# Statistics of x two tiles ahead, folds moved among the x tiles, and the last block's c and q kept on chip for the way back

### Which function is being tuned?

```python
def reference(x, ...):                                   # x: (4, 4096, 1024)
    u = rms_norm(x, norm_in_g)
    pool_x, pool_z, m_x, m_z = split(u @ w_in)           # four times 1024 columns
    y_pool = pool_mixer(pool_x) * silu(pool_z)
    c = silu(centred_depthwise_conv(m_x))                # 5 taps
    q, k, v = headwise(c, w_q), headwise(c, w_k), headwise(m_x, w_v)
    gates = concat(q, k, v) @ w_gates + b_gates
    h = mlstm_forward(q, k, v, gates) + mlstm_backward(q, k, v, gates)   # chunks of 128
    y_m = (norm(h) * mh_norm_w + skip_w * c) * silu(m_z)
    return rms_norm(x + concat(y_pool, y_m) @ w_out, norm_out_g)
```

### What was edited?

The first three x tiles are loaded before the first weight block. Folds 1 to 4 follow x tiles 0, 1 and 2; folds 5 to 7 and their eviction move into block 0. From tile 5 on, the square sum and root of a tile are asked for two tiles ahead, not one. On the way back c and q of tiles 28 to 31 are read where they were made (`CTB[1]`, `QTB[1]`), so three loads of each are gone; loads of x for tiles 31 to 29 stand later in the order. The buffers for c change their numbers, and the semaphore that counted q, values and scores together is split.

```diff
@@ def x_list(tiles):
-        out.append((1.0, ([("xstat", 5)] if x == 5 else []) + [("xn", x)] + ([("xstat", x + 2)] if x < 3 else []) + ([("xdma", x + 3)] if 5 <= x + 3 < 32 else [])))
-        ahead = [("xstat", x + 1)] if 5 <= x < 31 else []
+        out.append((1.0, ([("xstat", 5), ("xstat", 6)] if x == 5 else []) + [("xn", x)] + ([("xstat", x + 2)] if x < 3 else []) + ([("xdma", x + 3)] if 5 <= x + 3 < 32 else [])))
+        ahead = [("xstat", x + 2)] if 5 <= x < 30 else []
@@ def fold_lists(b):
     if b == 0:
-        return [(1.0, [])] + [(0.3, [("bdt", i)]) for i in range(24, 32)]
+        return [(0.3, [("fold", cc)]) for cc in range(5, 8)] + [(0.3, [("foldev",)])] + [(0.3, [("bdt", i)]) for i in range(24, 32)]
@@ def order():
-    steps = [("xdma", 0), ("wmx", 0)] + [("xdma", x) for x in range(1, 5)] + [("wmx", j) for j in range(1, 4)]
+    steps = [("xdma", x) for x in range(3)] + [("wmx", 0), ("xdma", 3), ("xdma", 4)] + [("wmx", j) for j in range(1, 4)]
     steps += [("gdiag",), ("cd", 0), ("cd", 1), ("xstat", 0), ("grow", 0), ("grow", 1)]
-    steps += [s for f in folds[:5] for s in f] + [("xstat", 1), ("wca", 0), ("fold", 0), ("fold", 1)]
+    steps += [s for f in folds[:5] for s in f] + [("xstat", 1), ("fold", 0)]
     for x in range(5):
         steps += [s for _, e in x_list([x]) for s in e]
-        if x == 0:
-            steps += [s for f in folds[5:] for s in f]
-        if x < 3:
-            steps += [("fold", 2 * x + 2), ("fold", 2 * x + 3)]
-    steps += [("foldev",), ("wcd", 1), ("wcp", 2), ("wcp", 3)]
+        steps += {0: [("wca", 0), ("fold", 1), ("fold", 2)], 1: [s for f in folds[5:] for s in f] + [("fold", 3)], 2: [("fold", 4)]}.get(x, [])
+    steps += [("wcd", 1), ("wcp", 2), ("wcp", 3)]
...
-    steps += [("ldx", 30), ("ldx", 29)]
     for T in range(31, 16, -1):
-        steps += ([("ldx", 31)] if T == 29 else []) + [("ldc", T - 1), ("ldqv", T - 1)]
+        steps += {29: [("ldx", 31), ("ldx", 30)], 28: [("ldx", 29)]}.get(T, []) + ([("ldc", T - 1)] if T <= 28 else []) + [("ldqv", T - 1)]
@@ def sp_program(sp, k):      (ldqv)
             sp.after("pe", "B", 0, 31, 1)
             sp.wait_ge("qst1", 32)
-            if T <= 29:
+            if T <= 28:
                 sp.after("pe", "B", 1, T + 2, 1)
-            sp.wait_ge(f"qst{b % 2}", 16 * ((b - 4) // 2 + 1))
-            e.dma_start(out=k.Q3[T % 2][:, :, :], in_=k.Q_s[b - 4, :, ...]...).then_inc(s[f"ldqv{T % 2}"], 16)
+            if T <= 27:
+                sp.wait_ge(f"qst{b % 2}", 16 * ((b - 4) // 2 + 1))
+                e.dma_start(out=k.Q3[T % 2][:, :, :], in_=k.Q_s[b - 4, :, ...]...).then_inc(s[f"ldq{T % 2}"], 16)
@@ def c_of(lane, k, T):
-    if T == 31:
+    if T >= 28:
         lane.after("act", "conv", 7, 7)
-        return k.CTB[1][:, 3, :, :]
+        return k.CTB[1][:, T - 28, :, :]
@@ def qv_of(lane, k, T):
-    lane.wait_ge(f"ldqv{T % 2}", 48 * ((31 - T) // 2 + (1 - T % 2)))
+    lane.wait_ge(f"ldqv{T % 2}", 32 * ((31 - T) // 2 + (1 - T % 2)))
+    if T >= 28:
+        lane.after("dve", "q", 7, 7)
+        return k.QTB[1][:, T - 28, :, :], k.VA3[T % 2], k.ST[T % 2]
+    lane.wait_ge(f"ldq{T % 2}", 16 * ((27 - T) // 2 + 1))
@@ def pool_program(pool, k):      (ym)
             if T <= 29:
                 pool.after("pe", "wo", T + 2, 1)
             else:
-                pool.after("pe", "B", 0, 31, 1)
+                pool.after("pe", "B", 1, T, 1)
```

More of the change, by code:

```diff
@@ L683, in sp_program @@
             b, i = T // 4, T % 4
[L684 to L689, removed]
+            sp.after("pool", "ym", T + 3)
             sp.wait_ge(f"cst{b % 2}", 16 * ((b - 4) // 2 + 1))
-            e.dma_start(out=k.C3[T % 3][:, :, :], in_=k.C_s[b - 4, :, i * 1024:(i + 1) * 1024].rearrange("p (c q) -> p c q", q=128)).then_inc(s[f"ldc{T % 3}"], 16)
+            e.dma_start(out=k.C3[(T - 1) % 3][:, :, :], in_=k.C_s[b - 4, :, i * 1024:(i + 1) * 1024].rearrange("p (c q) -> p c q", q=128)).then_inc(s[f"ldc{(T - 1) % 3}"], 16)
         elif kind == "ldqv":
@@ L696, in sp_program @@
             sp.wait_ge("qst1", 32)
-            if T <= 29:
+            if T <= 28:
                 sp.after("pe", "B", 1, T + 2, 1)
-            sp.wait_ge(f"qst{b % 2}", 16 * ((b - 4) // 2 + 1))
-            e.dma_start(out=k.Q3[T % 2][:, :, :], in_=k.Q_s[b - 4, :, i * 1024:(i + 1) * 1024].rearrange("p (c q) -> p c q", q=128)).then_inc(s[f"ldqv{T % 2}"], 16)
+            if T <= 27:
+                sp.wait_ge(f"qst{b % 2}", 16 * ((b - 4) // 2 + 1))
+                e.dma_start(out=k.Q3[T % 2][:, :, :], in_=k.Q_s[b - 4, :, i * 1024:(i + 1) * 1024].rearrange("p (c q) -> p c q", q=128)).then_inc(s[f"ldq{T % 2}"], 16)
             sp.after("pe", "U", 0, 30, 3)
@@ L713, in sp_program @@
                 sp.after("pe", "U", 1, T + 2, 3)
-            sp.wait_ge(f"ldc{T % 3}", 16 * (ldx_nth(T) - (1 if T % 3 == 1 else 0)))
             e.dma_start_transpose(out=k.CT3[T % 2][:].rearrange("p (c q) -> p c q", q=128),
-                                  in_=k.C3[T % 3][:, :, :].rearrange("p c q -> p (c q)")).then_inc(s[f"ldct{T % 2}"], 16)
+                                  in_=c_of(sp, k, T)[:, :, :].rearrange("p c q -> p (c q)")).then_inc(s[f"ldct{T % 2}"], 16)
         elif kind == "ldh":
@@ L764, in c_of @@
 def c_of(lane, k, T):
-    if T == 31:
+    if T >= 28:
         lane.after("act", "conv", 7, 7)
-        return k.CTB[1][:, 3, :, :]
-    lane.wait_ge(f"ldc{T % 3}", 16 * (ldx_nth(T) - (1 if T % 3 == 1 else 0)))
-    return k.C3[T % 3]
+        return k.CTB[1][:, T - 28, :, :]
+    lane.wait_ge(f"ldc{(T - 1) % 3}", 16 * ((27 - T) // 3 + 1))
+    return k.C3[(T - 1) % 3]
 def qv_of(lane, k, T):
@@ L936, in pool_program @@
             c = c_of(pool, k, T)
-            if T == 31:
+            if T >= 28:
                 pool.wait_ge("cst1", 32)
-            elif T <= 29:
+                pool.after("pe", "S", 0, 31)
+                pool.after("pe", "cT", 31)
+                pool.after("pe", "gate", 7)
+            if T <= 29:
                 pool.wait_ge(f"ldct{T % 2}", 16 * ((31 - T) // 2))
```

### What did one profiled run look like?

One profiled execution on the slowest core, in us unless ns is written; L12 is line 12 of the kernel. 1 busy time (PEld: TensorE's weight loads), 2 busy tenths in 40 slices (PEclk: granted clock), 3 DMA queues, 4 the chain that ended last, 5 costly groups with the idle time before them and its releaser, 6 DMA issues.

```text
span 791.8 us, 16304 instructions; the slowest of 8 cores (783.2 to 791.8 us)
## 1 busy us (share of the span) xinstructions
PE 687.2 (87%) x5260; PEld 431.3 (54%) x5260; DVE 425.2 (54%) x875; ACT 375.4 (47%) x652; POOL 272.7 (34%) x337
## 2 busy tenths in 40 slices
PE   4888899988898798888895789999999999999786
PEld 3544555654455455454574456666665556666352
DVE  4423535242456766757565455455655656455663
ACT  4355645664647667465553243444434443344231
POOL 2523322211206334255252134233333444333362
PEclk8599999999999999999999799999999999999899
DMA  8614879596955934949887962767777556667612
GB/s 240 220 54 101 170 161 164 93 129 122 208 156 140 232 110 125 240 100 155 237 145 127 217 117 53 158 114 166 141 132 164 119 117 128 153 135 127 140 54 80
DMA packets 87186, 113.78 MB, mean 144 GB/s; under 512 B 45552, under 2 KB 59376, under 8 KB 85568
## 3 DMA queue, kind: packets, MB, share of 16 engines
q1 hardware_dynamic: 81136, 101.97, 56.1%
q0 software_dynamic: 5968, 10.76, 11.3%
HBM read 78.73 MB, written 34.88 MB: 143 GB/s over the span
## 4 chain that ended last, share of the span: by engine, by line
PE 46%; DVE 15%; issue 15%; DMA 10%; POOL 8%; ACT 3%; SPq 1%; DVEq 1%; POOLq 0%; ACTq 0%
PE ps_mm L1480 11%; PE ps_mm L1691 8%; PE ps_mm L1648 7%; PE ps_mm L1496 5%; DMA SR_s<-sb_sr 4%; POOL sb_tt L948 4%; DMA sb_ut<-sb_xn 3%; DVE sb_bs L1365 2%; DVE sb_cs L1345 2%; PE ps_bb L1587 2%; DMA sb_st<-SR_s 2%; DVE sb_tt L1385 2%; PE ps_pd L1600 2%; DVE sb_xn L1202 2%; DMA sb_xt<-xl 1%
## 5 line engine op out<-in xcount | busy, mean ns | idle before, releaser
L1480 PE MATMUL ps_mm<-sb_ut,sb_w_mx 128*128 128x512 bf16 (+1 forms) x512 | 123.9, 391 | 4.8 <-DMA sb_ut<-sb_xn 2.5
L1345 DVE SCALAR_TENSOR_TENSOR sb_cs<-sb_cs,sb_gd,ps_pd 128x514 f32<-128x514 f32 x112 | 83.6, 747 | 31.9 <-PE ps_pd L1600 28.0
L1110 ACT ACTIVATE sb_cb<-sb_cs,sb_gd 128x514 bf16<-128x514 f32 x120 | 85.3, 717 | 20.2 <-DVE sb_cs L1345 19.1
L1496 PE MATMUL ps_mm<-sb_mxt,sb_cd 128*128 128x512 bf16 x320 | 79.4, 382 | 8.7 <-DVE sb_sr L1316 6.3
L1480 PEld LDWEIGHTS ps_mm<-sb_ut,sb_w_mx 128*128 128x128 bf16 x512 | 49.8, 100 | 61.6 <-issue 12.8
L948 POOL TENSOR_TENSOR sb_tt<-sb_tt,sb_c 128x1024 f32<-128x1024 f32 x15 | 31.9, 2130 | 129.1 <-DVE sb_tt L1385 129.1
L1055 ACT ACTIVATE sb_mxt<-ps_mm 128x512 bf16<-128x512 f32 (+1 forms) x64 | 37.8, 595 | 75.5 <-PE ps_mm L1480 75.2
L1125 ACT ACTIVATE sb_px<-ps_mm 128x512 bf16<-128x512 f32 x34 | 20.3, 597 | 112.0 <-PE ps_mm L1636 112.0
L1202 DVE SCALAR_TENSOR_TENSOR sb_xn<-sb_xt,sb_ssr,sb_g_in 128x1024 bf16<-128x1024 f32 x32 | 43.4, 1356 | 50.5 <-POOL sb_ssr L844 48.1
L1636 PE MATMUL ps_mm<-sb_w_px,sb_utp 128*128 128x512 bf16 x240 | 61.2, 401 | 6.1 <-DVE sb_oo L1405 3.1
L1691 PE MATMUL ps_mm<-sb_w_out,sb_ym 128*128 128x512 bf16 x256 | 60.4, 379 | 3.6 <-POOL sb_ym L956 3.1
(11 more groups left out here) (176 smaller groups left out, 1325.9 us busy)
## 6 DMA issues: line engine op xcount, KB each, us to landing
sb_xt<-xl SPq DMA_DIRECT2D x32, 512.0 KB, 6.0
sb_oo<-xl SPq DMA_DIRECT2D x16, 512.0 KB, 10.0
out<-sb_oo SPq DMA_DIRECT2D x15, 512.0 KB, 3.8
HF_s<-sb_hf SPq DMA_DIRECT2D x14, 512.0 KB, 8.6
sb_hf<-HF_s SPq DMA_DIRECT2D x14, 512.0 KB, 8.9
VAR_s<-sb_var SPq DMA_DIRECT2D x16, 257.0 KB, 4.0
sb_wst<-w_mx SPq DMA_DIRECT2D x4, 1024.0 KB, 17.7
UT_s<-sb_ut SPq DMA_DIRECT2D x8, 512.0 KB, 5.3
```

The source lines that it names most:

```text
L1110: e.activation(out=k.CB[T % 2][h][:, :, :], in_=k.CS[h][:, :, :], func=AF.Copy, scale=k.GD[:, T - 16, 4 * d + h:4 * d + h + 1]).then_inc(s ...
L1345: op = e.scalar_tensor_tensor(out=k.CS[h][:, :, :], in0=k.CS[h][:, :, :], scalar=scale, in1=k.PD[:, :, 0:257], op0=ALU.mult, op1=ALU.add)
L1480: op = e.matmul(ps[:, 0:n], lhsT=k.WMX[:, cc // 2, kc, (cc % 2) * 128:(cc % 2 + 1) * 128], rhs=k.UT[b % 2][:, kc, 2:2 + n], start=(kc == 0 ...
L1496: op = e.matmul(ps[:], lhsT=k.CD[:, cc * 5 + j, :], rhs=k.MXT[b % 2][:, cc, j:j + 512], start=(j == 0), stop=(j == 4))
```

### How long did it take before?

| what | before |
|---|---|
| time, median of 3 runs | 792.3 us (790.95 to 795.96) |
| profiled execution, its own time | 792.83 us |
| span of its slowest core | 791.8 us |
| TensorE matmul busy | 687.2 us (87%) |
| VectorE busy | 425.2 us (54%) |
| ScalarE busy | 375.4 us (47%) |
| GpSimd busy | 272.7 us (34%) |
| TensorE in 20 to 40 us | 16.25 us busy, granted clock 0.57 |
| TensorE in 400 to 440 us | 29.26 us busy, granted clock 0.91 |
| TensorE in 440 to 480 us | 32.61 us busy, granted clock 0.91 |
| TensorE in 600 to 700 us | 95.03 us busy, granted clock 1.00 |

### What was predicted before the run?

Where the change acts, TensorE was taken to wait for data or run work others wait behind, not to be at its limit. 792.3 - 3 (start and block 0) - 3.7 (turn) = 785.6, so 786 us, between 780 and 792.

### Faster or slower?

The edit saved 1.3% of the run time.

The kernel after takes 782.97 us in the median, against 795.01 us of the kernel before in the same comparison. The ratio is 0.9874 (95% interval 0.9839 to 0.9908), which is about 10 us (0.0126 x 795.01); the two medians differ by 12.0 us. The profiled execution takes 783.55 us, 792.83 us before; its slowest core spans 782.4 us, 791.8 us before.

The account below looks back on a forecast made before the run.

Parts of the forecast that it names:

- 3 us off the start, of which folds in block 0 put back 2 to 2.5 us: Start: earlier x tiles and fewer folds between x tiles 0 and 3 save 3 us; folds 5 to 7 cost 2 to 2.5.
- net of about 3 us for the start and block 0 together: Start and block 0: gain at the start, less folds put back, plus shorter x tile waits, about 3 us off.
- Nothing changes for tile 5; some 2.4 us off one later wait, and tenths off others.: Block 0: tile 5's wait stays; earlier statistics take some 2.4 us off tile 6's 3.13 us wait, tenths off later ones.
- At the turn the score load stops holding TensorE, 3.7 us, and the gain stays.: Turn to the way back: TensorE's 3.71 us score wait goes, 3.7 us off, kept because TensorE is nearly full behind it.
- x, c and q all leave, so the load lands before it is wanted.: Turn: without two x loads, c and q sharing its queues, the score load (16.7 us to land before) lands in time.
- ScalarE stands at a square sum whose x has not landed.: Way to the slower side: ScalarE, in order, holds a projection's eviction, some 2 us for three or four tiles, giving 794 us.

### Why was the prediction right in its direction and short in its size?

The forecast was 786 us, 6.3 us less than before; the measured change is a ratio of 0.9874, about 10 us. The main cause of it is two waits that end: in block 0 of the way forward TensorE no longer waits for the statistics of x, and at the turn to the way back it no longer waits for its first score load. With the statistics two tiles ahead alone the kernel took 0.9917 of its time; with the way back alone 0.9891. The prediction had both waits; its other gain, 3 us from the start, did not come.

**3 us off the start, of which folds in block 0 put back 2 to 2.5 us.** The first term was wrong. It counted folds as the path between x tiles 0 and 3. With the new start alone the kernel took 1.0022 (0.9994 to 1.005) of its time and block 0 ended 2.3 us later. TensorE had less to do there and waited longer, 2.75 us for tile 2 and 3.81 us for tile 4, because VectorE builds the last fold weights (1.90 us) ahead of tile 2's normalising, and because tile 4's load lands no earlier (19.0 us) and its normalising took 2.95 us behind a GpSimd instruction that had started 0.02 us ahead, 1.28 us where it came first. The cost of folds inside block 0 was real: the first convolution came 2.5 us later. The prediction's net of about 3 us for the start and block 0 together was nearly met (3.4 us at the end of block 0 in the kernel after), but by other terms: the start and its folds lost 1.1 us up to the first convolution, and the waits gave more than forecast. That the sum fits is luck.

**Nothing changes for tile 5; some 2.4 us off one later wait, and tenths off others.** The prediction put the 3.13 us wait on tile 6; it is tile 7's (tile 6 was turned at 55.95 us without a wait). The mechanism was right and its size too small. The wait of tile 7 goes whole, 3.1 us, and tile 5's falls from 3.5 to 2.6 us: together 4.1 us, just what block 0 loses in the median with the statistics alone (29.8 to 25.7 us). The second part was not foreseen. VectorE's normalising of tile 5 took 2.20 us before because a GpSimd product of 1.25 us had started 0.14 us ahead of it; with another tile's statistics between the two it starts first and takes 1.28 us. The Trainium skill (SBUF — State Buffer, "Who interferes with whom") says that a VectorE instruction with two SBUF inputs and a GpSimd instruction that reads SBUF contend, and that issue order decides which blocks; both orders stand in these traces and agree. The blocks from there to tile 20 add another 1.4 us with the statistics alone (215.0 to 213.6 us).

**At the turn the score load stops holding TensorE, 3.7 us, and the gain stays.** Right in its cause, small in size: the turn loses 5.7 us (35.6 to 29.9 us). The slowest score load there lands after 4.6 to 7.4 us on the eight cores where it took 14.4 to 16.7 us. Beyond the wait itself the matmuls that follow run faster. TensorE's timeline from the product that reads the scores on, before and then after:

```profile
450.21 0.36 PE L1584 MATMUL ps_bb<-sb_va,sb_st 128*128 128x257 bf16 x1 [3.71 <-DMA sb_st<-SR_s]
...
451.44 3.00 PE L1648 MATMUL ps_mm<-sb_utp,sb_w_mz 128*128 128x256 bf16 x16
```

```profile
441.24 0.27 PE L1582 MATMUL ps_bb<-sb_va,sb_st 128*128 128x257 bf16 x1 [0.46 <-DVE sb_hf L1354]
...
441.90 1.91 PE L1646 MATMUL ps_mm<-sb_utp,sb_w_mz 128*128 128x256 bf16 x16
```

The same sixteen matmuls take 3.00 us after a wait of 3.71 us and 1.91 us without it; the granted clock was 0.83 in 450 to 460 us before and 1.00 in 440 to 450 us after. So it is on every core: 2.81 to 3.62 us before, 1.91 us after. From the first product to the end of the sixteen the median core took 4.2 us before and 2.6 us after, and the idle time ahead of that product fell from 4.1 to 0.5 us. Together this is 5.3 of the 5.7 us; the prediction had the wait and not the slower matmuls behind it.

**x, c and q all leave, so the load lands before it is wanted.** True, but more was taken away than was needed. With only the loads of x moved, the turn took 30.8 us; with the kernel after and its loads of x put back early, so that c and q alone are kept on chip, 30.5 us; with both steps 29.9 us. Counted from tile 31's reversed scores, the load landed after 20.3 to 22.1 us before, 17.0 to 19.3 us without the x, 14.6 to 15.7 us without c and q, and 9.2 to 12.5 us with neither; the product that reads it starts after 16.6 to 19.3 us where nothing holds it. So either step brings the landing to about the time it is wanted, and more brings nothing. The order on SyncE's queue fits; before, x, c and q were issued ahead of the scores:

```profile
429.55 1.32 SPq L741 DMA_DIRECT2D sb_oo<-xl  x2
431.02 0.52 SPq L691 DMA_DIRECT2D sb_c<-C_s  x1
432.32 0.33 SPq L700 DMA_DIRECT2D sb_q<-Q_s  x1
...
433.37 0.39 SPq L707 DMA_DIRECT2D sb_st<-SR_s  x1
```

The Trainium skill (DMA: Bandwidth & Descriptors, "Queues, rings and completion order") says that on each DMA engine one ring's descriptors are taken in order; the landing times here, 14 to 17 us after the issue with all, 12 to 14 us without x, 10 to 11 us without c and q, 5 to 7 us with neither, agree with that. Why c and q, of which 0.5 MB stood ahead of the scores, weighed more than 1 MB of x was not tried.

**ScalarE stands at a square sum whose x has not landed.** This way to the slower side did not happen: between 40 and 300 us the trace after shows no idle time of ScalarE before any of the 27 square sums on seven of the eight cores, and 0.2 us on the eighth.

**What went missing.** The ratios of the three parts multiply to 0.983 (0.9917 x 1.0022 x 0.9891), the whole is 0.9874; the difference is about 3.5 us. Each ratio has an interval of about 0.003 to either side, which makes some 5 us for the comparison, so this difference is not clear of noise. In the profiles the stretch between tiles 27 and 31 took 51.6 us after, 48.5 us before. On the slowest core VectorE can't write tile 30's reversed scores into their one buffer until the store of tile 29's has ended. The chain of waits, before and after:

```profile
405.24 11.33 DMA SR_s<-sb_sr
```

```profile
393.59 16.48 DMA SR_s<-sb_sr
```

Every kernel of this study but the one before took 49.8 us or more there, those with no lead on the way forward too, so part of the 3.1 us may be scatter of the one profile. Nor is that store the median core's loss: tile 30's reversed scores follow tile 29's after 17.3 us on the slowest core (12.2 us before), but after 11.8 us in the median over the cores (12.1 us before). A second buffer was not tried; this stays open.

### What carries over to other kernels?

Ask for the first step of a chain across three engines one tile earlier than its result seems to need; it costs only order, and here it was worth 4.1 us of waits in a single block. At a turn of direction, list what stands ahead of the one small load that is wanted first; here moving or dropping a part of it was nearly enough, and more brought little once the load landed in time. A wait can cost more than its length: count the matmuls behind it too. Work moved off a waiting engine gains little while the queue of another engine still decides when its next input is ready.

### What did the runs show of the hardware?

The same normalising instruction takes 1.28 or 2.20 us, by whether it or a GpSimd product starts first; the loser may also be GpSimd's addition of a single column, 0.22 or 1.17 us. Tile 4's normalising in the kernel with the new start alone met a longer GpSimd instruction (1.89 us) and took 1.98 to 2.95 us on six cores, 1.28 us on the two where it started first.

After a wait of 3.3 to 5.1 us at the turn sixteen matmuls of 256 columns took 2.81 to 3.62 us on the eight cores of the kernel before (granted clock 0.83 in 450 to 460 us on the slowest); after waits of 0.5 to 2.2 us in the kernel with only the loads of x moved they took 1.91 us on all eight.

On core 6 of the kernel after, the record of TensorE's granted clock reads 1.00 for 20 to 40 us, while eight matmuls of 512 columns took 3.57 us there at 33.93 us and 1.89 us at 43.18 us. The record reads so on five of the eight cores after and on one before; in the first stretch of an execution the length of the matmuls tells the clock, and the record may not.
